# Expert layers: the gate and up products come out turned, and each chunk's down product stands directly behind the next chunk's turn

## The chip, the cores and the metric

The kernel runs on one core of one Trainium2 chip. The metric is the device time of one execution in microseconds (us). Before the change it is 2023.94 us, the median of 3 runs (2023.17 to 2025.63).

## The reference, cut to what matters

The program is a chain of two transformer blocks in float32 over 512 tokens of width 1024. The change touches one part of the second block, the routed expert layer, which runs twice (DEPTH = 2):

```python
g_p, g_idx = lax.top_k(g_prob, 1)                       # one of 4 groups for each token
top_p, top_i = lax.top_k(jax.nn.softmax(e_sel, axis=-1), TOP_K)   # 2 of its 4 experts
...
def step(acc, xs):
    wg, wu, wd, cw = xs                                 # 1024x256, 1024x256, 256x1024
    y = (jax.nn.silu(t @ wg) * (t @ wu)) @ wd
    return acc + y.astype(jnp.float32) * cw[:, None], None
```

There are 16 experts. Each token needs 2 of them, so 512 tokens give 1024 rows of expert work in a layer.

## The kernel before, in words

Each layer sorts its token rows by expert and cuts them into chunks of 128 rows, every chunk with one expert. The number of chunks, n, is computed on the chip; with these inputs it is 16 in either layer. The engines walk over the chunks in loops with registers, four chunks in one pass of TensorE's and VectorE's loop.

For a chunk c the steps are these:

- `gather` (GpSimd, L1675) fetches its 128 token rows into `xg[b]`, b = c % 2.
- `turn_rows` (TensorE, L1841) turns them with 8 transposes into `psT`. ScalarE copies four blocks (L2170) and VectorE four (L2499) into `xgT[b]`, with scale and shift.
- `gate_up` (TensorE, L1860): 8 products, each with one block of `xgT` as the stationary operand (128x128) and one block of the expert's weights as the moving operand (512 columns: 256 of gate, 256 of up). The result in `psA[b]` has the tokens on the partitions. For chunk 0 it is `gate_up_first` (L1850), in two pieces around the turn of chunk 1.
- ScalarE takes the SiLU of the gate half (L2177), VectorE multiplies it by the up half into `hid[b]` (L2506).
- `turn_hidden` (TensorE, L1867) turns `hid` with 2 transposes into `psS`, and VectorE copies that into `hidT` (L2515).
- `down` (TensorE, L1875): 4 products of 512 columns with `hidT` as the stationary operand, into the two halves of `psO`.
- `output`: VectorE multiplies each half by a gate row into `ysb[b]` (L2522), and ScalarE issues the store of the 512 KB to `ys` (L2181). VectorE's first half waits until the store of the chunk before has landed (`y_stored`).

The order is written out by hand and is a software pipeline. In iteration c of its loop TensorE turns the rows of chunk c+2, turns the hidden rows of chunk c, makes gate and up of chunk c+1, and then down of chunk c. So SiLU and product of chunk c lie beside the down product of chunk c-1 and the turn of chunk c+2. For the last two chunks there are branches of their own: `last_gate` (L1895) and `last_up` (L1902) make gate and up as separate groups of 256 columns.

The expert weights (3 MB a chunk) lie in 4 buffers. The sync queue loads the weights of chunk c+4 when the second half of down of chunk c is done (L1582, L1583). A product in float32 shows in the trace as two weight loads and two matmul records, a transpose as one of each.

After the last chunk (`down` into `ylast`, L2528) TensorE adds the rows of the last chunk and the gathered rows of the others (L1948, L1956).

Of the kernel before, what the change touches and what calls it, by code (L numbers as in the profile page):

```python
# [15 lines left out]
NT, KD = S // P, D // P  # L16
# [1233 lines left out]
def second_block(nc, d, keep, stack, sems):  # L1250
# [70 lines left out]
    sg, hid, hidT = part(8192, 2, D_EXP), part(8704, 2, D_EXP), part(9216, 2, D_EXP)  # L1321
# [132 lines left out]
    ht_ready = per_layer("ht_ready")  # L1454
    ht_copied = per_layer("ht_copied")
# [102 lines left out]
    if True:  # L1558
# [162 lines left out]
        def _(pe):  # L1721
# [84 lines left out]
            def experts(l):  # L1806
# [37 lines left out]
                def gate_up_first(ks):  # L1844
                    if ks[0] == 0:
                        pe.wait_ge(gb_copied, (6, 8)[l])
                        pe.wait_ge(exp_loaded[l][0], 32)
                    for k in ks:
                        pe.wait_ge(xt_done[l][k // 4], k % 4 + 1)
                        m = nc.tensor.matmul(psA[:, 0, :], xgT[:, 0, k, :], gu_w[0][:, k, :],  # L1850
                                             start=(k == 0), stop=(k == KD - 1))
                    if ks[-1] == KD - 1:
                        m.then_inc(gu_ready[l], 1)

                def gate_up(c, b, w, use):
# [3 lines left out]
                    for k in range(KD):  # L1859
                        m = nc.tensor.matmul(psA[:, b, :], xgT[:, b, k, :], gu_w[w][:, k, :],  # L1860
                                             start=(k == 0), stop=(k == KD - 1))
                    m.then_inc(gu_ready[l], 1)

                def turn_hidden(c, b):
                    pe.wait_ge(hid_ready[l], c + 1)
                    for k in range(2):
                        m = nc.tensor.transpose(psS[:, b, tile(k)], hid[:, b, tile(k)], ident[:])  # L1867
                    m.then_inc(ht_ready[l], 1)

                def down(c, b, w):  # L1870
                    pe.wait_ge(ht_copied[l], c + 1)
                    for half in range(2):
                        pe.wait_ge(yc_copied[l], 2 * c + half + 1)
                        for k in range(2):
                            m = nc.tensor.matmul(psO[:, half, :], hidT[:, b, tile(k)],  # L1875
# [13 lines left out]
                def last_gate(c, b, w, use, ks):  # L1889
                    if ks[0] == 0:  # L1890
# [3 lines left out]
                    for k in ks:  # L1894
                        m = nc.tensor.matmul(psA[:, b, 0:D_EXP], xgT[:, b, k, :], gu_w[w][:, k, 0:D_EXP],  # L1895
                                             start=(k == 0), stop=(k == KD - 1))
# [1067 lines left out]
```

## Time and profile before

| | us |
|---|---|
| median of 3 runs | 2023.94 |
| the profiled execution, its own time | 2023.69 |
| its span, first to last instruction | 2022.0 |
| TensorE (PE) busy | 1977.7 (98%) |
| PE weight loads busy (beside the matmuls) | 1075.8 (53%) |
| VectorE busy | 762.4 (38%) |
| ScalarE busy | 561.9 (28%) |
| chunks' gate and up, L1860 | 196.9, 448 records |
| chunks' down, L1875 | 115.7, 256 records |
| hidden transposes, L1867 | 12.3, 64 records |

The two expert loops run from 1391 to 1563 us and from 1829 to 2001 us of the span. Busy time of TensorE is the union of its records, which overlap: a matmul record is longer than the distance to the next one. So the pace of a group is read from the starts: a row of the timeline gives the start of the first record, the time until the end of the last one, and their number.

### The profile page before, as it was taken

To read this page: it belongs to the slowest core of one execution; us is meant where nothing else is said; L and a number is where in the kernel's file an instruction comes from. 1 tells how busy PE (TensorE), PEld (TensorE's weight loads), DVE (VectorE), ACT (ScalarE), POOL (GpSimd) and SP (SyncE) were. 2 spreads that over 40 slices of the span, in tenths; PEclk is the share of its full clock that TensorE was granted. 3 is DMA by queue.
4 is the path that set the end of the run, shared out by engine and by line. 5 is a ranking of instruction groups with operands and counts; after the bars stand their busy time and mean duration, and the time that the engine had idled before them with its cause. 6 is when DMAs were issued, how large, how long until landed. Compare 5 with 4: busy or idle time off the path is not lost.

```text
span 2022.0 us, 25679 instructions
## 1 busy us (share of the span) xinstructions
PE 1977.7 (98%) x9120; PEld 1075.8 (53%) x9120; DVE 762.4 (38%) x1660; ACT 561.9 (28%) x1227; POOL 730.7 (36%) x1057
## 2 busy tenths in 40 slices
PE   9999999999999999999999999999999899989998
PEld 6545556655465455566554556545445444445444
DVE  1344433333202344333464638435322411334234
ACT  3234332215112343322152316422111311122110
POOL 1767676757575767676300121001101000001001
PEclk9999999999999999999999999999999999989999
DMA  7332434242355333433754220118996521139995
GB/s 289 113 123 84 161 105 152 89 177 102 133 177 165 142 122 123 141 115 109 276 215 163 78 83 1 64 38 325 386 368 227 222 83 42 63 132 363 368 366 201
DMA packets 74030, 337.95 MB, mean 167 GB/s; under 512 B 8712, under 2 KB 11206, under 8 KB 59334
## 3 DMA queue, kind: packets, MB, share of 16 engines
q1 hardware_dynamic: 41688, 216.98, 28.7%
q0 software_dynamic: 27920, 103.82, 14.6%
q10 hardware_dynamic: 4320, 15.73, 1.9%
q8 instruction: 71, 1.16, 0.2%
q14 instruction: 31, 0.25, 0.0%
HBM read 292.47 MB, written 44.04 MB: 166 GB/s over the span
## 4 chain that ended last, share of the span: by engine, by line
PE 91%; DVE 4%; DMA 2%; issue 2%; ACT 1%; DVEq 1%; PEldq 0%; SPq 0%; PEld 0%; ACTq 0%; POOLq 0%
PE psA L464 25%; PE psA L1730 10%; PE psA L456 9%; PE psA L1860 9%; PE psA L1767 6%; PE psA L627 5%; PE psSO L1875 5%; PE psT L443 3%; PE psA L505 3%; PE psSO L534 3%; PE psSO L544 2%; PE psT L1841 1%; DVE pool_mem L2707 1%; PE psSO L565 1%; PE psSO L600 1%
## 5 line engine op out<-in xcount | busy, mean ns | idle before, releaser
L464 PE MATMUL psA<-gB,pool_mem 128*128 128x512 f32 x1024 | 455.3, 597 | 0.0
L395 POOL TENSOR_TENSOR pool_mem<-pool_mem,cs 128x256 f32<-128x256 f32 x448 | 269.6, 635 | 125.6 <-DMA pool_mem<-in_mod_w 125.0
L464 PEld LDWEIGHTS psA<-gB,pool_mem 128*128 128x128 f32 x1024 | 189.5, 190 | 224.2 <-issue 224.2
L399 POOL TENSOR_TENSOR pool_mem<-pool_mem 128x256 f32<-128x256 f32 x336 | 248.9, 769 | 30.9 <-issue 22.9
L1730 PE MATMUL psA<-pool_mem 128*128 128x512 f32 (+1 forms) x528 | 210.4, 558 | 5.7 <-DVE pool_mem L2305 2.3
L1860 PE MATMUL psA<-pool_mem 128*128 128x512 f32 x448 | 196.9, 592 | 0.0
L456 PE MATMUL psA<-pool_mem,gB 128*128 128x256 f32 (+2 forms) x768 | 189.6, 403 | 1.6 <-ACT gB L797 1.6
L456 PEld LDWEIGHTS psA<-pool_mem,gB 128*128 128x128 f32 x768 | 143.9, 190 | 43.5 <-issue 7.1
L1730 PEld LDWEIGHTS psA<-pool_mem 128*128 128x128 f32 x528 | 100.5, 192 | 109.7 <-issue 99.5
L1681 POOL DMA_INDIRECT pool_mem<-xs_scratch,idx x4 | 3.9, 966 | 364.3 <-DVE idx L2439 363.7
L1860 PEld LDWEIGHTS psA<-pool_mem 128*128 128x128 f32 x448 | 82.9, 190 | 93.7 <-issue 93.7
L1875 PE MATMUL psSO<-pool_mem 128*128 128x512 f32 x256 | 115.7, 594 | 2.0 <-DVE pool_mem L2515 1.8
L1767 PE MATMUL psA<-pool_mem 128*128 128x512 f32 x256 | 113.9, 595 | 0.8 <-issue 0.8
L627 PE MATMUL psA<-pool_mem 128*128 128x512 f32 x256 | 111.9, 594 | 0.0
L2170 ACT ACTIVATE pool_mem<-psT,mT,amul 128x128 f32<-128x128 f32 x128 | 48.2, 457 | 217.0 <-DVE pool_mem L2522 103.2
L443 PEld LDWEIGHTS psT<-ident,pool_mem 128*128 128x128 f32 x624 | 74.0, 141 | 52.4 <-issue 44.6
L407 POOL DMA_DIRECT2D pool_mem<-in_mod_w x56 | 50.4, 904 | 127.4 <-issue 120.1
L996 DVE LOAD_MASK_SELECT pool_mem<-psA x48 | 0.7, 14 | 243.0 <-PE psA L464 243.0
L443 PE MATMUL psT<-ident,pool_mem 128*128 128x128 f32 x624 | 88.4, 274 | 3.5 <-DVE pool_mem L975 1.9
L2522 DVE TENSOR_TENSOR pool_mem<-psSO,gB 128x512 f32<-128x512 f32 x60 | 39.2, 687 | 137.8 <-DMA ys_scratch<-pool_mem 127.7
L1672 POOL COPY idx<-idx 128x1 int32 x28 | 6.6, 237 | 228.0 <-PE psT L1841 228.0
L852 ACT ACTIVATE pool_mem<-pool_mem,rl 128x512 f32<-128x512 f32 x128 | 84.7, 710 | 7.7 <-DVE rl L1039 7.6
(334 smaller groups left out, 2494.6 us busy)
## 6 DMA issues: line engine op xcount, KB each, us to landing
pool_mem<-in_w_gu SPq DMA_DIRECT2D x32, 2048.0 KB, 10.0
pool_mem<-in_mod_w POOLq DMA_DIRECT2D x56, 1024.0 KB, 7.8
pool_mem<-in_w_dn SPq DMA_DIRECT2D x32, 1024.0 KB, 13.6
pool_mem<-in_w_qk SPq DMA_DIRECT2D x24, 1024.0 KB, 4.9
ys_scratch<-pool_mem ACTq DMA_DIRECT2D x30, 512.0 KB, 9.8
ys_scratch<-pool_mem POOLq DMA_DIRECT2D x1, 12288.0 KB, 44.9
pool_mem<-in_odd_w_in SPq DMA_DIRECT2D x5, 2048.0 KB, 13.7
pool_mem<-in_w_out SPq DMA_DIRECT2D x4, 2048.0 KB, 8.4
```

Source lines behind the costliest of these rows:

```text
L395: nc.gpsimd.tensor_tensor(wm[:, b, k], wm[:, b, k], c_all[:, k].to_broadcast([P, MCH]), ALU.mult)
L399: nc.gpsimd.tensor_tensor(wm[:, b, k], wm[:, b, k], wm[:, b, n + k], ALU.add)
L443: m = nc.tensor.transpose(psT[:, e % 2, tile(i)], block_in, ident[:])
L456: m = nc.tensor.matmul(psA[:, n % 2, 0:cols], hT[:, k, tile(t)], w[:, k, :], start=(k == 0), stop=(k == KD - 1))
L464: m = nc.tensor.matmul(psA[:, n % 2, :], w(i), src[:, k, :], start=(i == 0), stop=(i == len(ks) - 1))
L505: m = nc.tensor.matmul(psA[32 * t:32 * t + 32, n % 2, 0:2 * P], around(hT_wide[:, k, :])[:, c, t], near_w[:, k, :], start=(k == 0), stop=( ...
L627: m = nc.tensor.matmul(psA[:, half, :], mixT[:, k, tile(t)], width(OUT_SLOT[half], 512)[:, k, :], start=(k == 0), stop=(k == KD - 1))
L852: nc.scalar.activation(prob[:, h, 0:keys], prob[:, h, 0:keys], ACT.Copy, scale=rl[:, h:h + 1]).then_inc(p_normed, 1)
L1730: m = nc.tensor.matmul(psA[:, n % 2, 0:width], lhs, rhs, start=(i == 0), stop=(i == len(pairs) - 1))
L1767: m = nc.tensor.matmul(psA[:, half, :], mixT[:, k, tile(t)], halves[half][0][:, k, :], start=(k == 0), stop=(k == KD - 1))
L1860: m = nc.tensor.matmul(psA[:, b, :], xgT[:, b, k, :], gu_w[w][:, k, :], start=(k == 0), stop=(k == KD - 1))
L1875: m = nc.tensor.matmul(psO[:, half, :], hidT[:, b, tile(k)], down_w[w][:, k, half * 512:half * 512 + 512], start=(k == 0), stop=(k == 1))
```

## The change

Four things are changed, all in the expert layers.

1. Gate and up come out turned. The weights become the stationary operand (`gu_w[w][:, k, tile(r)]`, 128x128) and the chunk's rows the moving one (`xgT[:, b, k, :]`, 128 columns). What were 8 products of 512 columns are now 4 quarters (two of gate, two of up) of 8 products of 128 columns, each quarter a group that sums over k. `hid` then has the hidden units on the partitions.
2. `turn_hidden` and VectorE's copy (`hidden_out`) are gone, with their two semaphores. `down` takes `hid` itself as the stationary operand.
3. On TensorE `down(c)` stands right behind `turn_rows(c+2)` and ahead of `gate_up(c+1)`. ScalarE and VectorE follow: `output(c)` stands ahead of `silu(c+1)` and `times_up(c+1)`.
4. Chunk 0 makes two quarters ahead of the turn of chunk 1 and two behind it, and the last two chunks follow the same pattern.

```diff
-                def gate_up_first(ks):
...
+                def quarter(out, w, b, r, ks=range(KD)):
+                    for i, k in enumerate(ks):
+                        m = nc.tensor.matmul(out, gu_w[w][:, k, tile(r)], xgT[:, b, k, :], start=(i == 0), stop=(i == KD - 1))
+                    return m
...
                 def gate_up(c, b, w, use):
                     for half in range(2):
                         pe.wait_ge(xt_done[l][half], c + 4)
                     pe.wait_ge(exp_loaded[l][w], 32 * use)
-                    for k in range(KD):
-                        m = nc.tensor.matmul(psA[:, b, :], xgT[:, b, k, :], gu_w[w][:, k, :],
-                                             start=(k == 0), stop=(k == KD - 1))
+                    for r in range(4):
+                        m = quarter(psA[:, b, tile(r)], w, b, r)
                     m.then_inc(gu_ready[l], 1)
 
-                def turn_hidden(c, b):
+                def down(c, b, w):
                     pe.wait_ge(hid_ready[l], c + 1)
-                    for k in range(2):
-                        m = nc.tensor.transpose(psS[:, b, tile(k)], hid[:, b, tile(k)], ident[:])
-                    m.then_inc(ht_ready[l], 1)
-
-                def down(c, b, w):
-                    pe.wait_ge(ht_copied[l], c + 1)
                     for half in range(2):
                         pe.wait_ge(yc_copied[l], 2 * c + half + 1)
                         for k in range(2):
-                            m = nc.tensor.matmul(psO[:, half, :], hidT[:, b, tile(k)],
+                            m = nc.tensor.matmul(psO[:, half, :], hid[:, b, tile(k)],
...
-                gate_up_first((0, 4, 1, 5))
+                gate_up_first((0, 1))
                 turn_rows(1, 1, 1)
-                gate_up_first((2, 6, 3, 7))
+                gate_up_first((2, 3))
...
                             with pe.If(c + 2 < n):
                                 turn_rows(c + 2, b, 2 * i + w // 2 + 2)
-                                turn_hidden(c, b)
+                                down(c, b, w)
                                 gate_up(c + 1, 1 - b, then, use)
-                                down(c, b, w)
...
                             with act.If(c + 2 < n):
                                 rows_out(c + 2, b)
+                                output(c, b)
                                 silu(c + 1, 1 - b)
-                                output(c, b)
...
                             with dve.If(c + 2 < n):
                                 rows_out(c + 2, b)
-                                hidden_out(c, b)
+                                output(c, b)
                                 times_up(c + 1, 1 - b)
-                                output(c, b)
```

On TensorE this is one iteration of the chunk loop in the second layer, before. L1841 is `turn_rows`, L1867 `turn_hidden`, L1860 `gate_up`, L1875 `down`; a number behind x counts calls in the kernel.

```order
L1867 MATMUL psSO<-ident,pool_mem 128x128 [waits hid_ready1]
L1867 MATMUL psSO<-ident,pool_mem 128x128
L1858 ISA [waits xt_done1_1,xt_done1_0]
L1860 MATMUL psA<-pool_mem 128x512 [waits exp_loaded1_0]
L1860 MATMUL psA<-pool_mem 128x512 x7
L1873 ISA [waits ht_copied1]
L1875 MATMUL psSO<-pool_mem 128x512 [waits yc_copied1]
L1875 MATMUL psSO<-pool_mem 128x512
```

The same place after the change, with the end of the turn of the rows (L1839) ahead of it; L1874 is `down`, L1844 a product of a quarter.

```order
L1839 MATMUL psT<-ident,pool_mem 128x128 [waits xt_done1_1]
L1839 MATMUL psT<-ident,pool_mem 128x128 x3
L1872 ISA [waits hid_ready1]
L1874 MATMUL psSO<-pool_mem 128x512 [waits yc_copied1]
L1874 MATMUL psSO<-pool_mem 128x512
L1872 REGISTER_ALU
L1874 MATMUL psSO<-pool_mem 128x512 [waits yc_copied1]
L1874 MATMUL psSO<-pool_mem 128x512
L1864 ISA [waits xt_done1_1,xt_done1_0]
L1844 MATMUL psA<-pool_mem 128x128 [waits exp_loaded1_0]
L1844 MATMUL psA<-pool_mem 128x128 x31
```

The wait for `hid_ready` has moved from two transposes to the down product, and the gate and up products (32 calls where there were 8) stand behind it instead of ahead.

On VectorE, the same iteration before. L2499 copies the turned rows, L2515 the turned hidden rows, L2506 makes `hid`, L2522 writes the output.

```order
L2499 TENSOR_SCALAR pool_mem<-psT,amul,mT 128x128 [waits xt_ready1_1]
L2499 TENSOR_SCALAR pool_mem<-psT,amul,mT 128x128 x3
L2515 COPY pool_mem<-psSO 128x256 [waits ht_ready1]
L2506 TENSOR_TENSOR pool_mem<-pool_mem,psA 128x256 [waits sg_ready1]
L2519 ISA
L2522 TENSOR_TENSOR pool_mem<-psSO,gB 128x512 [waits yc_half1_0,y_stored1]
L2522 TENSOR_TENSOR pool_mem<-psSO,gB 128x512 [waits yc_half1_1]
```

And after, where L2492 copies the turned rows, L2511 writes the output and L2499 makes `hid`:

```order
L2492 TENSOR_SCALAR pool_mem<-psT,amul,mT 128x128 [waits xt_ready1_1]
L2492 TENSOR_SCALAR pool_mem<-psT,amul,mT 128x128 x3
L2508 ISA
L2511 TENSOR_TENSOR pool_mem<-psSO,gB 128x512 [waits yc_half1_0,y_stored1]
L2511 TENSOR_TENSOR pool_mem<-psSO,gB 128x512 [waits yc_half1_1]
L2499 TENSOR_TENSOR pool_mem<-pool_mem,psA 128x256 [waits sg_ready1]
```

The copy is gone, and `hid` of the next chunk now stands behind the output, with its wait for the store (`y_stored`).

## Rows read from the trace of the kernel before

**Rows 1.** The page, the chain that ended last, shares by engine

```profile
PE 91%; DVE 4%; DMA 2%; issue 2%; ACT 1%; DVEq 1%; PEldq 0%; SPq 0%; PEld 0%; ACTq 0%; POOLq 0%
```

**Rows 2.** By stretch: busy PE, PEld, DVE, ACT, POOL, then clock, DMA share, GB/s

```profile
1391.00:1541.00 150.00, 149.68 (x454) 73.84 (x452) 47.12 (x118) 24.59 (x65) 14.46 (x24) 1.00 0.98 375
```

**Rows 3.** Timeline of PE, one chunk: start us, length us, engine line, xcount [idle before]

```profile
1528.05 1.04 PE L1841 MATMUL psT<-ident,pool_mem 128*128 128x128 f32 x8
1528.92 0.38 PE L1867 MATMUL psSO<-ident,pool_mem 128*128 128x128 f32 x2
1529.14 7.03 PE L1860 MATMUL psA<-pool_mem 128*128 128x512 f32 x16
1536.01 3.60 PE L1875 MATMUL psSO<-pool_mem 128*128 128x512 f32 x8
1539.44 1.04 PE L1841 MATMUL psT<-ident,pool_mem 128*128 128x128 f32 x8
```

**Rows 4.** Timeline of ACT and DVE behind the same gate and up products

```profile
1536.21 0.38 ACT L2177 ACTIVATE pool_mem<-psA 128x256 f32<-128x256 f32 x1 [1.10 <-PE psA L1860]
1536.63 0.42 DVE L2506 TENSOR_TENSOR pool_mem<-pool_mem,psA 128x256 f32<-128x256 f32 x1 [2.68 <-ACT pool_mem L2177]
```

**Rows 5.** Timeline of PE and PEld: products with few columns elsewhere in the kernel

```profile
1389.00 1.75 PEld L1886 LDWEIGHTS psSO<-pool_mem 128*128 128x128 f32 x15 [0.24 <-issue]
...
1672.96 2.01 PE L2120 MATMUL psA<-pool_mem,poolw 128*128 128x128 f32 x16
...
1672.96 0.83 PE L2120 MATMUL psA<-pool_mem,poolw 128*128 128x128 f32 x6
...
269.79 1.09 PE L544 MATMUL psSO<-pool_mem 128*64 128x128 f32 x16
```

**Rows 6.** Timeline of PE and DVE at the end of the first expert layer

```profile
1550.84 0.38 PE L1867 MATMUL psSO<-ident,pool_mem 128*128 128x128 f32 x2
...
1558.31 3.62 PE L1902 MATMUL psT<-pool_mem 128*128 128x256 f32 x16
...
1561.97 0.42 DVE L2511 TENSOR_TENSOR pool_mem<-pool_mem,psT 128x256 f32<-128x256 f32 x1 [5.35 <-PE psT L1902]
...
1562.92 0.42 DVE L2515 COPY pool_mem<-psSO 128x256 f32<-128x256 f32 x1 [0.53 <-PE psSO L1867]
...
1563.48 3.70 PE L1875 MATMUL psSO<-pool_mem 128*128 128x512 f32 x8 [0.59 <-DVE pool_mem L2515]
```

**Rows 7.** Timeline of PE and DVE at the start of the first expert layer

```profile
1380.73 1.36 DVE L2499 TENSOR_SCALAR pool_mem<-psT,amul,mT 128x128 f32<-128x128 f32 x4 [4.36 <-PE psT L1841]
...
1384.69 1.04 PE L1841 MATMUL psT<-ident,pool_mem 128*128 128x128 f32 x8
...
1390.70 1.07 PE L1841 MATMUL psT<-ident,pool_mem 128*128 128x128 f32 x8
...
1397.35 1.37 DVE L2499 TENSOR_SCALAR pool_mem<-psT,amul,mT 128x128 f32<-128x128 f32 x4 [0.64 <-issue]
...
1399.18 3.69 PE L1875 MATMUL psSO<-pool_mem 128*128 128x512 f32 x8 [0.32 <-DVE pool_mem L2515]
```

**Rows 8.** Timeline of ACT's DMA issues and DVE: stores, and outputs that wait for them

```profile
1403.80 0.40 ACTq L2181 DMA_DIRECT2D ys_scratch<-pool_mem  x1
...
1416.92 1.29 DVE L2522 TENSOR_TENSOR pool_mem<-psSO,gB 128x512 f32<-128x512 f32 x2 [5.21 <-DMA ys_scratch<-pool_mem]
...
1418.38 0.34 ACTq L2181 DMA_DIRECT2D ys_scratch<-pool_mem  x1
...
1429.21 1.29 DVE L2522 TENSOR_TENSOR pool_mem<-psSO,gB 128x512 f32<-128x512 f32 x2 [6.11 <-DMA ys_scratch<-pool_mem]
...
1841.61 0.36 ACTq L2181 DMA_DIRECT2D ys_scratch<-pool_mem  x1
...
1854.06 1.29 DVE L2522 TENSOR_TENSOR pool_mem<-psSO,gB 128x512 f32<-128x512 f32 x2 [4.54 <-DMA ys_scratch<-pool_mem]
```

**Rows 9.** DMA issues of the whole kernel: the shortest landing of a repeated transfer

```profile
macc_scratch<-pool_mem POOLq DMA_DIRECT2D x56, 128.0 KB, 2.1
```

More of the change, by code:

```diff
@@ L1319, in ygat @@
         return xm[:, 2 * t + i, :] if t < 2 else part(2 * D * (t - 2) + D * i, D)
-    sg, hid, hidT = part(8192, 2, D_EXP), part(8704, 2, D_EXP), part(9216, 2, D_EXP)
+    sg, hid = part(8192, 2, D_EXP), part(8704, 2, D_EXP)
     tab_at = 9728
@@ L1842, in turn_rows, with gate_up_first @@
                         m.then_inc(xt_ready[l][half], 1)
-                def gate_up_first(ks):
[L1845 to L1850, printed above, removed]
-                                             start=(k == 0), stop=(k == KD - 1))
-                    if ks[-1] == KD - 1:
+                def quarter(out, w, b, r, ks=range(KD)):
+                    for i, k in enumerate(ks):
+                        m = nc.tensor.matmul(out, gu_w[w][:, k, tile(r)], xgT[:, b, k, :], start=(i == 0), stop=(i == KD - 1))
+                    return m
+                def gate_up_first(quarters):
+                    for r in quarters:
+                        if r == 0:
+                            pe.wait_ge(gb_copied, (6, 8)[l])
+                            pe.wait_ge(exp_loaded[l][0], 32)
+                            for i, k in enumerate((0, 4, 1, 5, 2, 6, 3, 7)):
+                                pe.wait_ge(xt_done[l][k // 4], k % 4 + 1)
+                                m = nc.tensor.matmul(psA[:, 0, tile(0)], gu_w[0][:, k, tile(0)], xgT[:, 0, k, :],
+                                                     start=(i == 0), stop=(i == KD - 1))
+                        else:
+                            m = quarter(psA[:, 0, tile(r)], 0, 0, r)
+                    if r == 3:
                         m.then_inc(gu_ready[l], 1)
@@ L1893, in last_gate @@
                         pe.wait_ge(exp_loaded[l][w], 32 * use)
-                    for k in ks:
-                        m = nc.tensor.matmul(psA[:, b, 0:D_EXP], xgT[:, b, k, :], gu_w[w][:, k, 0:D_EXP],
-                                             start=(k == 0), stop=(k == KD - 1))
-                    if ks[-1] == KD - 1:
+                    m = quarter(psA[:, b, tile(r)], w, b, r)
+                    if r == 1:
                         m.then_inc(gu_ready[l], 1)
                 def last_up(b, w):
-                    for k in range(KD):
-                        m = nc.tensor.matmul(psT[:, b, 0:D_EXP], xgT[:, b, k, :], gu_w[w][:, k, D_EXP:],
-                                             start=(k == 0), stop=(k == KD - 1))
+                    for r in range(2):
+                        m = quarter(psT[:, b, tile(r)], w, b, 2 + r)
                     m.then_inc(gu_ready[l], 1)
```

17 lines of the change are left out of this document (4 added, 13 removed).

## The prediction, made before the changed kernel ran

> **What bounds the kernel now.** I read the chain that ended last first: 91% of it is TensorE [rows 1]. The busy time of the chunk loop comes next: in 150 us PE is busy 149.68, at the full clock (1.00, so 2.4 GHz), while DVE has 47 and ACT 25 [rows 2]. The DMA share is 0.98, so the transfers are close behind PE. The timeline of PE gives one chunk [rows 3]: turn of the rows 1528.05 to 1528.92, turn of the hidden rows to 1529.14, gate and up to 1536.01, down to 1539.44. That is 0.87 + 0.22 + 6.87 + 3.43 = 11.39 us without a gap. DVE and ACT are hidden wholly, so only what PE does and waits for counts.
>
> The pace of records comes from the same rows. The last record of a group is longer than the step to the next: 592 ns at 512 columns, about 273 at 128 (two transposes end 0.38 after their start, 0.11 apart). Gate and up: (7.03 - 0.592) / 15 = 0.429 us a record. Transposes: (1.04 - 0.273) / 7 = 0.110.
>
> **Gate and up in quarters.** 8 calls of 512 columns are 16 records; 32 calls of 128 columns are 64. Were only columns counted, 64 records at a quarter of 0.429 would cost the same 6.87. But each record now needs its own 128x128 weight load. L1886 has such loads under products of only 7 columns: (1.75 - 0.19) / 14 = 0.1114 us apart [rows 5] (one load lasts 0.19). L2120 has the very shape, 128x128 with 128 columns: its first six records give (0.83 - 0.275) / 5 = 0.111, all sixteen with a wait in their middle (2.01 - 0.275) / 15 = 0.116 [rows 5]. Bounds: 0.110, the pace of transposes, and 0.116. I take 0.1115: 64 x 0.1115 = 7.14, **+0.27 a chunk**. That L2120's products don't accumulate is the one difference; I see no reason for a price in it.
>
> **Turn of the hidden rows and the copy gone.** PE saves **0.22 a chunk** [rows 3]. The copy on DVE lay beside gate and up and gives nothing in the loop.
>
> **The down product behind the turn.** This is the new wait. Today gate and up of c end, and 3.43 us of down plus 0.87 of turns follow before hid(c) is needed. Now only the turn lies between. Let X be the start of the last record of gate and up. Hidden units: that record ends at X + 0.27; ACT starts 0.04 later (a record from 1535.58 ends at 1536.17, ACT at 1536.21), takes 0.38, DVE starts 0.04 later and takes 0.42 [rows 3, 4]. So hid is written at X + 1.15. The down product has two waits; where today it starts behind DVE's copy, DVE ends at 1563.34 and PE starts at 1563.48, 0.13 to 0.14 later [rows 6]. So down starts at X + 1.28. The turn fills X + 0.11 to X + 0.98. PE stands for **0.29 to 0.30 a chunk**. Bounds: none if ACT and DVE hid themselves, 0.5 if the hops were twice as long.
>
> After a wait down is also slower. Eight records last 3.60 in the stream and 3.69 to 3.70 behind a wait [rows 3, 6, 7], since the first weight load is in the open: **+0.10 a chunk**.
>
> Sum of a chunk: +0.27 - 0.22 + 0.29 + 0.10 = **+0.44, a chunk of 11.83**.
>
> **One layer.** From the turn of chunk 2 to the last down product today: 1563.48 - 1390.70 = 172.78 [rows 6, 7]. What changes in it:
> - Chunks 1 to 13: 13 x 0.44 = +5.7.
> - Chunk 0: down today waits for DVE, which is busy with routing weights ahead of rows_out(2) and the copy; down starts at 1399.18 with 0.32 idle, and the iteration takes 12.06 (the turn of chunk 15 starts at 1539.44; less 12 x 11.39 that is 12.06 after 1390.70). Now hid(0) is long ready: 0.87 + 3.43 + 7.14 = 11.44. **-0.6.**
> - Chunk 14 has no turn ahead of down, so the whole 1.28 - 0.11 = 1.17 shows, then 3.53 and 7.14: 11.84. Today 1550.84 to the end of the last up record's slot, 1558.31 + 16 x 0.2155 = 1561.76, is 10.92. **+0.9.**
> - Chunk 15: today from there to down 1.72, through product, turn, copy. Now X + 0.31 (the up record ends), product 0.42, hop 0.13: 0.86 - 0.11 = 0.75. **-1.0.**
>
> Together +5.0 a layer. At the head of the first layer the turn of chunk 1 starts at 1384.69 today, held up by products that began in the slow clock. Now the first quarter ends with the eighth copied block, near 1380.73 + 1.36 + 0.3 = 1382.4, and the second takes 1.8, so 1384.2, half a us earlier; 16 more records at 0.1115 instead of 0.107 take 0.15 to 0.2 back: -0.3. In the second layer I take nothing. **Both layers: 2 x 5.0 - 0.3 = +9.7.**
>
> **What stands behind the store.** hid(c+1) on DVE now stands behind output(c), which waits for the store of c-1, and SiLU(c+1) on ACT behind the issue of output(c)'s store. The first stores are slow: issued 1403.80, landed by 1416.92, 13.1 us; the second 10.8; the first of layer two 12.45 [rows 8]. Output(0) now runs behind rows_out(2) (1397.35 + 1.37, and 0.3 earlier), so its store goes at 1399.9 and lands at 1413.0. Output(1) then ends at 1414.3, the store's issue at 1414.8. SiLU(2) is due at 1413.8: turn of 2 at 1390.4, + 11.33 (X of chunk 1), + 11.83 + 0.31. About 1.0 late, and 0.3 more at the next chunk by the 10.8; in layer two some 0.4. **+1.7 together.** Bounds: nothing, if the store meets fewer loads, and rival three. Later there is room: a landing of 13.1 plus the 1.46 from output to issue is 14.6 against 11.83, but the rows of the second store (10.8) fit in with the 7.5 us that output may lag.
>
> The gathers behind the last chunk and the closing products start from the same points as today, relative to the last down; I take nothing. The weights of c+4 are released one gate and up earlier, while PE doesn't wait for weights today: nothing.
>
> Sum: 2023.69 (the profiled execution; 0.25 under the median) + 9.7 + 1.7 = 2035.1. I say **2035**.
>
> **Rivals.**
> First, not slower: the turned products run at the pace of transposes, 0.110, and hid is ready when the turn ends, which takes away the stall and the open load. Then a chunk has 64 x 0.110 - 6.87 - 0.22 = -0.05; chunk 0 has -0.7, chunk 14 -0.45 (3.43 + 7.04 against 10.92), chunk 15 -1.0, so 2 x (13 x -0.05 - 0.7 - 0.45 - 1.0) - 0.3 = -5.9, and 2018. It decides from a chunk of 11.39, that is from stall, open load and records' surplus of 0.22 together. For it: 64-wide weights come at (1.09 - 0.279) / 15 = 0.054 [rows 5], so loads can be faster. Against: those are half as wide and lie side by side, and ACT and DVE together take 0.8 of the 0.87 even without hops. Chance 4%. "TensorE: Matmul & The Clock Gate" of the Trainium skill, section "Back-to-back issue gap", gives about 81 ns a matmul in a stream of loads and products of 128 columns, which would make a chunk's 64 records 5.2 us, an estimate by that page; it stands on this rival's side, and the trace's 0.111 for this shape speaks against it.
>
> Second, PE's code. One pass of TensorE's loop (four chunks and their branches) grows by 24 calls in the main branch and as many in the branch of chunk 14, per chunk, each call two loads and two products. If code must be fetched again at loop ends and skips, PE stands. Nearest row: the shortest transfer, 2.1 us [rows 9]; once in each of the 8 passes +17, so 2052. Against: today nothing stands idle at any chunk's start. "Runtime: NRT & Kernel Launch" of the skill, section "Instruction fetch mechanics", says that a taken branch whose target isn't held forces a fetch ahead of execution, and gives TensorE room for 2048 instructions; by the calls a pass has 4 x (160 + 144 + 16) = 1280 loads and products (an estimate: two of each a product, one a transpose) and some branches, so it would still fit. Chance 8%.
>
> Third, the stores. If in the first four chunks of each layer every store takes the 13.1 us of the first, each chunk lasts 14.6: 8 x 2.8 = 22 in place of 1.7, so 2055. For it: the DMA share of 0.98, and loads that are now released sooner. Against: the landings fell from 13.1 to 10.8 in the same load, and a slower chunk asks for less. Chance 10%.
>
> **Numbers.** My forecast has 78%, its own range 2030 to 2041 (0.1 us a chunk either way for hop and pace, and the stores' bounds). The range to 2046 takes in a part of the third. A measurement tells about 0.2% (4 us) from no change. Slower: 95%; same 3%; faster 2%, half and half from the first rival and the foot of my range.
>
> **What would show it.** In the profile after: L1844 in groups of 64 records 0.1115 apart; a chunk of 11.83; PE idle some 0.3 before L1874, released by DVE's L2499, 26 times, and 1.2 twice; L2499 later than its SiLU + 0.04 only in the first two chunks of a layer. It is wrong if records come closer than 0.110 or further than 0.116, if PE doesn't wait there, or if gaps stand at other places (the turn, gate and up) or DVE's output holds hid up throughout.

## The result, and the profile after

The changed kernel takes 2044.65 us (median of 4 runs, 2043.11 to 2046.67); the kernel before takes 2023.56 us in the same session (4 runs, 2021.28 to 2025.63). The ratio is 1.0103 with a 95% interval of 1.0091 to 1.0116: slower by 21.1 us. The forecast was 2035, its own range 2030 to 2041, and the range with a part of a rival reached to 2046. So the sign held, and the measured time lies in the upper part that was left to a rival; the loss is nearly twice the 11 us of the forecast, and 8.7 us of it have no term in the sum.

The profiled execution after took 2043.11 us (span 2041.5), the one before 2023.69 (span 2022.0): 19.5 us of span to explain. The page first, engine totals and the shares of the chain, which answers to [rows 1]:

```profile
PE 1988.0 (97%) x10560; PEld 1196.7 (59%) x10560; DVE 753.1 (37%) x1628; ACT 561.6 (28%) x1227; POOL 730.7 (36%) x1057
...
PE 89%; DVE 4%; issue 2%; ACT 2%; DMA 1%; DVEq 1%; another core or an unknown queue 0%; SPq 0%; ACTq 0%; POOLq 0%
```

TensorE still sets the end. There is one new entry, "another core or an unknown queue": a wait for which the trace finds no releaser. ScalarE's closing copy at the end of layer 1, marked "remote" below, has it.

One chunk on PE (start us, length us, engine line, idle before in brackets), which answers to [rows 3]:

```profile
1530.28 1.04 PE L1839 MATMUL psT<-ident,pool_mem 128*128 128x128 f32 x8
1531.45 3.70 PE L1874 MATMUL psSO<-pool_mem 128*128 128x512 f32 x8
1534.98 7.31 PE L1844 MATMUL psA<-pool_mem 128*128 128x128 f32 x64
1542.12 1.04 PE L1839 MATMUL psT<-ident,pool_mem 128*128 128x128 f32 x8
```

Turn to turn is 11.84 to 11.86 us, 24 times in two layers. The 64 records take 1542.12 - 1534.98 = 7.14, down 3.53, and turn to down is 1.17 where the turn alone takes 0.87: the stall is 0.30. ACT and DVE in between (same columns) show the chain that the prediction wrote as X + 1.15:

```profile
1530.48 0.38 ACT L2170 ACTIVATE pool_mem<-psA 128x256 f32<-128x256 f32 x1 [9.90 <-PE psA L1844]
1530.90 0.42 DVE L2499 TENSOR_TENSOR pool_mem<-pool_mem,psA 128x256 f32<-128x256 f32 x1 [5.22 <-ACT pool_mem L2170]
```

The end of layer 1 is where the picture departs from [rows 6]. Before, DVE's two pieces of output and ACT's closing copy behind the last down product, which starts at 1563.48, and the first closing product:

```profile
1565.49 0.69 DVE L2528 TENSOR_TENSOR pool_mem<-psSO,gB 128x512 f32<-128x512 f32 x1 [2.15 <-PE psSO L1875]
...
1567.21 0.69 DVE L2528 TENSOR_TENSOR pool_mem<-psSO,gB 128x512 f32<-128x512 f32 x1 [1.02 <-PE psSO L1875]
...
1567.97 0.60 ACT L2202 ACTIVATE pool_mem<-psT 128x512 f32<-128x512 f32 x1 [9.07 <-PE psT L1932]
...
1568.70 3.69 PE L1948 MATMUL psSO<-pool_mem 128*128 128x512 f32 x8 [0.77 <-ACT pool_mem L2202]
```

After, PE, DVE and ACT in order of time:

```profile
1566.05 0.42 DVE L2504 TENSOR_TENSOR pool_mem<-pool_mem,psT 128x256 f32<-128x256 f32 x1 [6.47 <-PE psT L1844]
1566.61 3.69 PE L1874 MATMUL psSO<-pool_mem 128*128 128x512 f32 x8 [0.61 <-DVE pool_mem L2504]
...
1569.58 0.69 DVE L2517 TENSOR_TENSOR pool_mem<-psSO,gB 128x512 f32<-128x512 f32 x1 [3.11 <-PE psSO L1874]
...
1571.75 0.69 DVE L2517 TENSOR_TENSOR pool_mem<-psSO,gB 128x512 f32<-128x512 f32 x1 [1.47 <-PE psSO L1874]
...
1571.82 0.65 PE L1925 MATMUL psT<-ident,pool_mem 128*128 128x128 f32 x4 [1.52 <-issue]
...
1574.60 0.60 ACT L2195 ACTIVATE pool_mem<-psT 128x512 f32<-128x512 f32 x1 [11.75 <-remote]
...
1575.33 6.42 PE L1941 MATMUL psSO<-pool_mem 128*128 128x512 f32 x8 [2.86 <-ACT pool_mem L2195]
```

Read the three pairs of a PE row and what picks it up. Down starts at 1566.61; DVE picks up its first half 2.97 later, its second half 5.14 later (before: 2.01 and 3.73, at 1565.49 and 1567.21 behind 1563.48). The closing transposes start at 1571.82 and are written up as ended at 1572.47, but ACT, whose only wait is for them, starts at 1574.60 (before it started as they ended). PE's records start in their usual pace, 0.429 apart; their ends are modelled in the trace. What they signal comes late: by the trace's times of the semaphore updates, these three come 0.97, 1.42 and 2.10 behind the ends of their records, where before they come 0.01 to 0.02 behind. Nor is it only the message that is late. The closing transposes stand behind a `pe.drain()`, and they start 5.21 behind the start of down where 3.80 is usual, which is 1.4 more, as late as the signal of the second half (in tail_drained below both are 2.9 late in layer 1 and 2.2 in layer 2). So TensorE itself is done later than its records say, as far as the drain tells. From the start of the last down product to ACT's closing copy it is 7.99 us, 4.49 before. In layer 2 it is 7.31, and there the signal of the last up product is late too, by 0.65.

And then L1941 takes 6.42 for its 8 records (3.69 before). The windows (busy us of PE, PEld, DVE, ACT, POOL, then granted clock, DMA share, GB/s) say why:

```profile
1570.00:1575.00 5.00, 0.95 (x5) 0.42 (x4) 2.42 (x4) 0.40 (x1) 2.24 (x3) 0.90 0.95 353
1575.00:1580.00 5.00, 4.67 (x6) 2.09 (x7) 1.97 (x2) 1.68 (x3) 0.00 (x0) 0.50 1.02 401
...
2025.00:2030.00 5.00, 5.00 (x10) 2.12 (x9) 2.16 (x3) 0.00 (x0) 0.00 (x0) 0.70 0.23 93
```

PE worked 0.95 of the 5 us ahead of 1575, and ran the next stretch at 0.50 (1.2 GHz). Before, the same places have 1.00. "TensorE: Matmul & The Clock Gate" of the Trainium skill, section "What's actually happening", describes this as a clock that idling lowers and activity releases; the trace agrees, idle first, half clock behind it.

Where the 19.5 us are, piece by piece (differences of starts between the two traces; "turn 2" is the turn of the third chunk):

| stretch | before | after | difference |
|---|---|---|---|
| start to turn 2 of layer 1 | 1390.70 | 1388.43 | -2.27 |
| turn 2 to last down, layer 1 | 172.78 | 178.18 | +5.40 |
| last down to ACT's closing copy, layer 1 | 4.49 | 7.99 | +3.50 |
| closing copy to turn 2 of layer 2 | 260.58 | 262.86 | +2.28 |
| turn 2 to last down, layer 2 | 172.74 | 178.83 | +6.09 (0.65 of it a late signal) |
| last down to closing copy, layer 2 | 4.49 | 7.31 | +2.82 |
| closing copy to the end | 16.20 | 17.88 | +1.68 |

The first and the fourth lie in work that the change doesn't touch. Over all versions run here the first ends at 1388.4 to 1395.9, and the fourth takes 257.8 to 265.2 (gathers_late, which delays it, left out), with PE at half clock for 3.4 to 13.7 us ahead of each layer, in no order that follows the edits; I read them as scatter. One part of the fourth does belong to the change: it begins with the half clock of layer 1, and PE's next transposes start 12.14 behind ACT's closing copy, 9.41 before. What of these 2.7 us lasts to the end can't be told from the scatter. What is left: 5.40 + 5.44 = 10.8 us of loop where 10.0 was forecast, and **6.97 us of late signals and 1.7 us of half clock at the end, 8.7 together, which the forecast put at nothing**.

### The profile page after: what moved, and what is told of

It reads as the page before. It is cut to its first block, busy times and chain, and to the rows that moved or that the text cites. A ratio compares the mean times of both kernels' runs of the same rounds, so it can differ in the third digit from the quotient of the medians.

```text
span 2041.5 us, 28519 instructions
## 1 busy us (share of the span) xinstructions
PE 1988.0 (97%) x10560; PEld 1196.7 (59%) x10560; DVE 753.1 (37%) x1628; ACT 561.6 (28%) x1227; POOL 730.7 (36%) x1057
## 4 chain that ended last, share of the span: by engine, by line
PE 89%; DVE 4%; issue 2%; ACT 2%; DMA 1%; DVEq 1%; another core or an unknown queue 0%; SPq 0%; ACTq 0%; POOLq 0%
PE psA L464 24%; PE psA L1844 11%; PE psA L1728 9%; PE psA L456 9%; PE psSO L1874 6%; PE psA L1765 5%; PE psA L627 5%; PE psT L443 3%; PE psA L505 3%; PE psSO L534 3%; PE psSO L544 2%; DVE pool_mem L2694 1%; PE psSO L565 1%; PE psSO L600 1%; PE psT L1497 1%
## 5 line engine op out<-in xcount | busy, mean ns | idle before, releaser
L1844 PEld LDWEIGHTS psA<-pool_mem 128*128 128x128 f32 x1952 | 223.0, 192 | 14.4 <-issue 14.4
L1844 PE MATMUL psA<-pool_mem 128*128 128x128 f32 x1952 | 223.4, 275 | 0.0
L1728 PEld LDWEIGHTS psA<-pool_mem 128*128 128x128 f32 x528 | 99.3, 190 | 107.8 <-issue 100.3
L1874 PE MATMUL psSO<-pool_mem 128*128 128x512 f32 x256 | 118.1, 604 | 7.5 <-DVE pool_mem L2499 2.0
L1765 PE MATMUL psA<-pool_mem 128*128 128x512 f32 x256 | 113.9, 595 | 0.8 <-issue 0.8
L627 PE MATMUL psA<-pool_mem 128*128 128x512 f32 x256 | 111.9, 594 | 0.0
L2170 ACT ACTIVATE pool_mem<-psA 128x256 f32<-128x256 f32 x32 | 12.3, 383 | 291.3 <-PE psA L1844 291.3
L816 ACT ACTIVATE pool_mem<-psA 128x256 f32<-128x256 f32 x32 | 12.3, 383 | 257.9 <-PE psA L456 257.9
## 6 DMA issues: line engine op xcount, KB each, us to landing
pool_mem<-in_w_dn SPq DMA_DIRECT2D x32, 1024.0 KB, 13.9
```

What stands on the lines that cost most here:

```text
L627: m = nc.tensor.matmul(psA[:, half, :], mixT[:, k, tile(t)], width(OUT_SLOT[half], 512)[:, k, :], start=(k == 0), stop=(k == KD - 1))
L1728: m = nc.tensor.matmul(psA[:, n % 2, 0:width], lhs, rhs, start=(i == 0), stop=(i == len(pairs) - 1))
L1765: m = nc.tensor.matmul(psA[:, half, :], mixT[:, k, tile(t)], halves[half][0][:, k, :], start=(k == 0), stop=(k == KD - 1))
L1844: m = nc.tensor.matmul(out, gu_w[w][:, k, tile(r)], xgT[:, b, k, :], start=(i == 0), stop=(i == KD - 1))
L1874: m = nc.tensor.matmul(psO[:, half, :], hid[:, b, tile(k)], down_w[w][:, k, half * 512:half * 512 + 512], start=(k == 0), stop=(k == 1))
```

## The experiments

Each row gives the two layers, us. "Late" adds up by how much two stretches exceed their usual length: from the start of the last up record to DVE's product (0.33, with 256 columns 0.42) and from the last down to the closing copy (4.49); "beside" counts the last up product's records that start behind the first packet of the closing gathers.

| version | chunk | turn 2 to last down | beside | late |
|---|---|---|---|---|
| before | 11.39 | 172.8, 172.7 | 0, 0 | 0, 0 |
| changed | 11.85 | 178.2, 178.8 | 8, 9 | 3.5, 3.5 |
| changed_again | 11.85 | 178.3, 179.6 | 8, 8 | 3.7, 3.6 |
| old_order | 11.46 | 171.7, 171.8 | 0, 0 | 0, 0 |
| old_order_fill | 11.46 | 171.8, 171.8 | 0, 0 | 0, 0 |
| tail_turned | 11.39 | 171.7, 171.7 | 0, 0 | 0, 0 |
| tail_straight | 11.46 | 171.8, 171.8 | 2, 2 | 1.5, 0 |
| tail_unturned | 11.85 | 178.9, 178.9 | 3, 3 (of 256 columns) | 0, 0 |
| order_only | 13.3 and more | 214.9, 211.7 | 3, 3 (of 256 columns) | 0, 0 |
| tail_split | 11.85 | 176.9, 176.9 | 0, 0 | 0, 0 |
| gathers_late | 11.85 | 178.2, 178.2 | 0, 0 | 0, 0 |
| gathers_behind_up | 11.85 | 178.2, 178.2 | 0, 0 | 0, 0 |
| tail_drained | 11.85 | 179.7, 179.8 | 11, 12 | 4.1, 3.3 |
| split_long | 11.85, one of 13.9; in layer 2 11.5 to 18.7 | 183.7, 223.5 | 24, 24 | 1.2, 1.1 (and 2.9 beside code fetch) |

### First round: form or order?

**old_order**, the turned products alone:

```diff
-                                down(c, b, w)
                                 gate_up(c + 1, 1 - b, then, use)
+                                down(c, b, w)
```

(and `silu`, `times_up` ahead of `output` again, and at a layer's end down between the two gate parts.)

> Turned 128-column products and no hidden turn, as in the changed kernel, but the down product stands behind the next chunk's products again, as before the change (on TensorE, VectorE and ScalarE). Priced from the two traces: per chunk +0.27 us for 64 records 0.1115 apart, -0.22 for the two hidden turns that go, no stall: 11.44 us a chunk, +1.3 us over 26 chunks. Theory F (the form of the closing products makes the signals of TensorE come late and lets its clock drop at the end of each layer, 4 to 5 us a layer): about 2034 us, and the closing copy of ScalarE starts some 2 us behind the closing transposes. Rival O (that loss belongs to the order, the stalls ahead of the down products): about 2025 us and no late signals.

Measured 2025.81 us (10 runs); ratio to before 1.000 (0.999 to 1.001). One chunk on PE:

```profile
1521.32 1.04 PE L1839 MATMUL psT<-ident,pool_mem 128*128 128x128 f32 x8
1522.20 7.31 PE L1844 MATMUL psA<-pool_mem 128*128 128x128 f32 x64
1529.34 3.60 PE L1874 MATMUL psSO<-pool_mem 128*128 128x512 f32 x8
1532.78 1.04 PE L1839 MATMUL psT<-ident,pool_mem 128*128 128x128 f32 x8
```

11.46, no gap: turned products cost 0.07 a chunk net (0.05 expected), but the first chunk and the layer's end give back more, and a layer from turn 2 to the last down is 1.0 shorter than before (171.8 for 172.8). In the total nothing of the form can be told. The order costs 11.85 - 11.46 = 0.39 a chunk: the stall of 0.30 and the weight load in the open. No signal is late, so the rival O got its number, for a reason that had yet to be found.

**tail_unturned**: the changed kernel with the last chunk of each layer as before (256-column products, hidden turn, copy).

> The changed kernel, but only the last chunk of each layer is computed as before the change: 256-column gate and up products, a hidden turn and its copy ahead of the last down product. That puts 1.0 us (turn 0.44, copy 0.53) back on the path of each layer. Theory F (form of the closing products): the 4 to 5 us a layer at its end go, 2044.7 - 9 + 2 = about 2037.5 us. Rival O (the order of the loop): about 2046.5 us, the late signals stay.

Measured 2036.54 us (4 runs), ratio 1.0055 (1.0038 to 1.0071). The late signals are gone and with them 8.1 us against the changed kernel, though the longer path costs 0.7 in layer 1. That is theory F's number.

**tail_turned**: the kernel before with only the last chunk turned.

> The kernel before, but only the last chunk of each layer is computed turned: 32 gate and 32 up records of 128 columns, no hidden turn for it, its down product reads hid directly. Saves 1.0 us a layer on the path. Theory F: +4 to 5 us a layer at its end, 2023.6 + 9 - 2 = about 2030.5 us, with TensorE at half clock for the first closing products. Rival O: about 2021.7 us, no late signals.

Measured 2024.84 us (10 runs), ratio 0.9999 (0.9989 to 1.0008), no late signals. Here F is wrong: the same 32 + 32 closing records, and nothing is late. It saves 1.1 a layer in the loop, but nothing of it shows in the total; in its trace the stretch between the layers is 3.8 longer.

**order_only**: 512-column products and the hidden turn kept, down ahead of gate and up.

> The kernel before with 512-column products and the hidden turn kept, but the down product stands ahead of the next chunk's products. Its wait then holds hid, the hidden turn (0.44) and its copy (0.42 and two signals of 0.1): about 1.05 us of stall a chunk, chunk 12.4 us, +27 us over 26 chunks. Theory F: no late signals at the end of a layer, about 2052 us. Rival O: another 8 us there, about 2060 us.

Measured 2103.67 us (4 runs), ratio 1.0381 (1.036 to 1.0401). No late signals, so the order alone doesn't bring them. But the price was badly underestimated: a chunk takes 13.3, not 12.4. DVE and PE in one chunk:

```profile
1455.53 0.42 DVE L2505 TENSOR_TENSOR pool_mem<-pool_mem,psA 128x256 f32<-128x256 f32 x1 [6.59 <-ACT pool_mem L2176]
...
1456.01 0.44 PE L1867 MATMUL psSO<-ident,pool_mem 128*128 128x128 f32 x2
...
1456.58 1.37 DVE L2498 TENSOR_SCALAR pool_mem<-psT,amul,mT 128x128 f32<-128x128 f32 x4 [0.63 <-PE psT L1841]
...
1457.86 0.41 DVE L2514 COPY pool_mem<-psSO 128x256 f32<-128x256 f32 x1
1458.41 2.00 PE L1875 MATMUL psSO<-pool_mem 128*128 128x512 f32 x2 [1.96 <-DVE pool_mem L2514]
```

The hidden turn is over at 1456.45, but its copy stands on DVE behind four copies of the next rows and starts at 1457.86. I had counted the copy's length and not its queue. PE waits 1.96, and its clock falls to half in several chunks. So what makes the changed order affordable at all is that the turned products need no hidden turn.

### Second round: the straight run, or the gathers beside it?

Neither form nor order alone brings the late signals, both together do. **tail_split** puts one thing back in the changed kernel, down of the last chunk but one between the gate parts:

```diff
-                                    down(c, b, w)
-                                    for r in range(2):
-                                        last_gate(c + 1, 1 - b, then, use, r)
+                                    last_gate(c + 1, 1 - b, then, use, 0)
+                                    down(c, b, w)
+                                    last_gate(c + 1, 1 - b, then, use, 1)
```

> The changed kernel with one thing put back at the end of each layer: the down product of the last chunk but one stands between the two 16-record gate parts of the last chunk (as before the change), so that its 64 closing records are no longer one straight run behind it. By itself this hides that down product's wait, about 0.9 us a layer. Theory S (the straight run of 64 closing records makes TensorE's last signals late): last down to ScalarE's closing copy is 4.5 us again instead of 8.0 and 7.3, and 2044.7 - 1.8 - 8 = about 2035 us. Rival L (the loop's order, with its stalls, makes them late): 8.0 and 7.3 stay, about 2043 us.

Measured 2035.91 us (4 runs), ratio 1.0049 (1.0034 to 1.0065); 4.49 in both layers. The number and the signals are those of theory S, but so are they of any cause that the place of down changes.

**tail_straight**: the old order in the loop, the changed kernel's order at the end (down, then 64 records in one run).

> The turned products with the old order in the loop, but at the end of each layer the order of the changed kernel: down of the last chunk but one, then the 64 closing records in one run. Costs the wait ahead of that down product, about 0.9 us a layer. Theory S (the straight run makes the last signals late): 2025.8 + 1.8 + 8 = about 2035.5 us, last down to ScalarE's closing copy 7 to 8 us. Rival L (it is the loop's order): about 2027.5 us and 4.5 us.

Measured 2024.02 us (median of 10 runs, 2022.09 to 2035.23), ratio 1.0009 (0.9996 to 1.0023): neither number. The run of 64 is there, and one layer of two is late, by 1.5:

```profile
1562.92 3.69 PE L1874 MATMUL psSO<-pool_mem 128*128 128x512 f32 x8 [0.59 <-DVE pool_mem L2504]
...
1566.72 0.65 PE L1925 MATMUL psT<-ident,pool_mem 128*128 128x128 f32 x4
...
1568.89 0.60 ACT L2195 ACTIVATE pool_mem<-psT 128x512 f32<-128x512 f32 x1 [9.71 <-PE psT L1925]
```

The transposes end at 1567.37 by the trace, ACT starts 1.5 later. (The wait of 0.9 that I expected ahead of down isn't there either: in this order the down product of the chunk before covers it.)

**gathers_late**: the changed kernel, GpSimd's eight closing gathers held until TensorE has drained.

> The changed kernel, but GpSimd's 8 closing gathers wait until TensorE has drained, so that no gather and no load stands beside the last gate, up and down products. They then end some 8 to 9 us later in each layer: about 2044.7 + 16 = 2061 us. Theory G (the late signals come from the traffic beside the closing records): last down to ScalarE's closing copy 4.5 us. Theory S or L (density of the records or the order, whatever the traffic): 7 to 8 us as in the changed kernel.

Measured 2054.13 us (one run, 7 less than expected), 4.49 in both layers. With the densest run of records and no gather beside it, nothing is late. The window over the last down product of layer 1:

```profile
1573.40:1577.20 3.80, 3.70 (x8) 1.44 (x8) 0.74 (x2) 0.00 (x0) 0.00 (x0) 1.00 0.00 0
```

So the gathers' traffic is needed. But tail_split has it too, at 0.87 and 268 GB/s over its last down product:

```profile
1567.60:1571.40 3.80, 3.70 (x8) 1.44 (x8) 0.69 (x1) 0.00 (x0) 2.88 (x4) 1.00 0.87 268
```

What differs is what the traffic meets first. In tail_split the first packet of the gathers moves at 1567.75, behind the last up record (1566.81). In the changed kernel the store of chunk 14 leaves 5.97 us ahead of the last up record, in tail_split 4.18; the gathers follow it 3.5 later in both, so in the changed kernel they start 1.8 sooner, and 8 up records start beside their packets.

**old_order_fill**, an attempt at a better version: three products nobody reads ahead of the first turn of layer 1.

> The turned products in the old order, and three idle-filling 512-column matmuls whose result nobody reads, ahead of the first chunk's turn of layer 1, where TensorE stands still for 2.8 us and its clock falls to half right behind it (3.4 to 6.8 us at half clock so far). If the fill holds the clock: about 1.7 to 3.4 us less, 2025.8 - 2.5 = about 2023 us. Rival (the clock falls all the same or the fill delays the turn): 2025.8 or 1 us more.

Measured 2023.07 us (11 runs), ratio 0.9993 (0.9984 to 1.0002). No difference that can be told; in its trace PE runs at half clock for 10.2 us there all the same, from 1369.7.

### Third round: the pause, the repeat, and the overlap

**tail_drained**: one `pe.drain()` between the last gate and the last up records.

> The changed kernel with one more instruction: TensorE drains between the last chunk's 32 gate records and its 32 up records, so that the 64 closing records are two runs of 32 with a pause of 0.2 to 0.5 us between them. Order, form and traffic stay. Theory S' (late signals need the one straight run beside the gathers): last down to ScalarE's closing copy 4.5 us in both layers, about 2044.7 + 0.8 - 8 = 2037.5 us. Rival P (they come by the phase of that stretch against something else, or by the place of the down product): 7 to 8 us stay in at least one layer, about 2045 us.

Measured 2048.61 us (4 runs), ratio 1.0109 (1.0089 to 1.0129); 7.42 and 6.68, and the last up product's signal 1.1 late in both layers. Theory S' falls: the run is broken, and no less is late (4.1 and 3.3). The pause moved the records 0.4 later against the gathers, and 11 and 12 stand beside them.

**changed_again**: the changed kernel once more.

> The changed kernel once more, word for word, to see whether a second profiled execution has the late signals at the same place. If they stand: 8.0 and 7.3 us from the last down to ScalarE's closing copy again, about 2044.7 us. If they come and go by chance: 4.5 us in one of the layers, and times some 4 us apart among the runs.

Measured 2043.97 us (4 runs, 2043.67 to 2045.19), ratio 1.0092 (1.0074 to 1.0109). 8.07 and 6.69, up's signal 0.1 and 1.4 late: 3.7 and 3.6 together, in both layers, as in the first profile (3.5 and 3.5). It is no chance of one execution. How it divides between up, down and transposes shifts.

**gathers_behind_up** moves one wait and nothing on TensorE:

```diff
                 for t in range(NT):
-                    if t == 2:
+                    if t == 0:
                         pool.wait_ge(gu_ready[l], n + 1)
```

> The changed kernel with one wait moved: GpSimd's closing gathers, of which so far only those of the third and fourth row tile waited for the last up product, all wait for it. Order and form of TensorE's work stay, 64 straight closing records included, and the last down product still has the full traffic beside it; but no 128-column record has a gather's packet beside it any more (8 or 9 of them in the changed kernel). Theory W (late signals come when 128-column records run beside the gathers' packets: in the traces so far 0 records beside them gave 0.0 us, 2 gave 1.5 or 0.0, 8 or 9 gave 3.5 to 3.7, 11 or 12 gave 3.3 to 4.1): last down to ScalarE's closing copy 4.5 us in both layers. The gathers start about 3 us later, which the end of a layer waits for in part: about 2044.7 - 7 + 3 = 2041 us. Rival (order or straight run, wherever the gathers are): 7 to 8 us stay, and the total is 2044.7 + 3 to 6.

Measured 2040.06 us (4 runs), ratio 1.0082 (1.0065 to 1.0098); 4.49 in both layers, as theory W asked. The end of layer 1:

```profile
1570.02 3.69 PE L1874 MATMUL psSO<-pool_mem 128*128 128x512 f32 x8 [0.59 <-DVE pool_mem L2504]
1570.27 0.94 POOL L1708 DMA_INDIRECT pool_mem<-ys_scratch,slots  x1 [45.18 <-PE psT L1844]
...
1572.04 0.69 DVE L2517 TENSOR_TENSOR pool_mem<-psSO,gB 128x512 f32<-128x512 f32 x1 [2.15 <-PE psSO L1874]
...
1573.76 0.69 DVE L2517 TENSOR_TENSOR pool_mem<-psSO,gB 128x512 f32<-128x512 f32 x1 [1.03 <-PE psSO L1874]
1573.83 0.65 PE L1925 MATMUL psT<-ident,pool_mem 128*128 128x128 f32 x4
...
1574.51 0.60 ACT L2195 ACTIVATE pool_mem<-psT 128x512 f32<-128x512 f32 x1 [8.23 <-PE psT L1925]
```

The same 64 records in one run, the same order, and every signal on time: 2.02, 3.74, 0.68. The gathers start beside the last down product now. The overlap with the up records is gone, and 4.6 us of the changed kernel's time (3.9 of changed_again's) with it, net of the later gathers. The intervals of the ratios still touch, so it is the traces that decide here, not the times.

**split_long**: tail_split with its last up product computed twice, to bring the overlap back in another way.

> The variant with the last down but one between the two gate parts, which showed no late signals, with its last up product computed twice in a row (the second overwrites the first with the same numbers): 32 more 128-column records a layer, +3.6 us each on the path, some 20 of them beside the gathers' packets. Theory W: late signals return, 3.5 us or more a layer between the last up record and ScalarE's closing copy: 2035.9 + 7.1 + 6 to 9 = about 2050 us. Rival (straight run behind the down product, or the loop's order): none, 2035.9 + 7.1 = 2043 us.

Measured 2088.49 us (4 runs), ratio 1.0305 (1.0288 to 1.0323): neither number, and mostly for another reason. In layer 1 the signal of the last up product is 1.2 late with 24 records beside the gathers, the rest on time. So overlap brings late signals back, as W says, but not in proportion to the records, as I had expected it to. The loop of layer 1 is as ever but for one stop of 2.3 in the turn at 1431, marked "issue". In layer 2 the loop falls apart. PE at the head of chunks with such a stop:

```profile
1896.66 0.68 PE L1839 MATMUL psT<-ident,pool_mem 128*128 128x128 f32 x2 [6.40 <-issue]
1899.28 1.44 PE L1839 MATMUL psT<-ident,pool_mem 128*128 128x128 f32 x6 [1.94 <-issue]
...
1926.86 1.47 PE L1839 MATMUL psT<-ident,pool_mem 128*128 128x128 f32 x8 [2.24 <-issue]
...
1958.79 0.68 PE L1839 MATMUL psT<-ident,pool_mem 128*128 128x128 f32 x2 [6.73 <-issue]
```

PE stands at the head of a chunk for 1.9 to 6.7 us with "issue" as the reason: the profile shows nothing that it waits for. The instruction queue of split_long's page points to the code:

```profile
q8 instruction: 107, 1.75, 0.3%
```

The changed kernel has 76, the kernel before 71. The packets are 16 KB each, and 28 of those of split_long fall between 1891.8 and 2066.3, in the later passes of layer 2's loop, where the changed kernel has none; from turn 2 to the last down this layer takes 223.5 where layer 1 takes 183.7. After the loop the closing transposes start 2.9 later than usual behind down. Both halves of down signal on time there, and packets of code fall at 2066.3 and 2067.6, so I count this as code fetch and not as a late signal; it isn't tested. The only edit against tail_split is 32 records and their loads in each of the loop's four end branches, code that runs once a layer. That is the forecast's second rival, alive one step further on. "Runtime: NRT & Kernel Launch" of the Trainium skill, section "Instruction fetch mechanics", says that a taken branch to code that isn't held forces a fetch before execution goes on; the trace agrees, with 1.9 to 6.7 us a time. Its figure of 2048 instructions for TensorE would by my count of loads and products (an estimate: 4 x 320 = 1280 in the changed kernel, 4 x 384 = 1536 here, branches and register work not counted) have left room here as well.

## Why the prediction was right, and where not

The sum was right for the loop, and the total stayed in the stated range by luck: the last two terms below missed by 1.7 us one way and 8.7 the other, and the measured 2044.65 is outside the forecast's own 2030 to 2041.

- **Records 0.1115 apart, +0.27 a chunk**: right; 7.14 in the changed kernel and in old_order.
- **No hidden turn, -0.22**: right; old_order's chunk is 11.46 for 11.44 by the terms.
- **Stall 0.29 to 0.30 and the open load 0.10**: right; the order's price is 0.39, and the stall reads 0.30. The chain X + 1.15 built from [rows 3, 4] and the hop from [rows 6] came out to 0.02 us.
- **A chunk of 11.83, a layer +5.0**: measured 11.85 and +5.40 and +5.44 (without the late signal). The rest is mostly the 0.02 a chunk and the first chunk, which gives back 0.5 where 0.6 was counted.
- **Stores, +1.7**: this step failed. Its term was read from landings of 13.1 and 10.8 us [rows 8]; what happened is this (ACT's DMA issues, outputs and SiLUs of the changed kernel):

```profile
1397.83 0.40 ACTq L2174 DMA_DIRECT2D ys_scratch<-pool_mem  x1
...
1407.33 1.29 DVE L2511 TENSOR_TENSOR pool_mem<-psSO,gB 128x512 f32<-128x512 f32 x2 [4.97 <-DMA ys_scratch<-pool_mem]
1408.78 0.34 ACTq L2174 DMA_DIRECT2D ys_scratch<-pool_mem  x1
1411.98 0.38 ACT L2170 ACTIVATE pool_mem<-psA 128x256 f32<-128x256 f32 x1 [9.92 <-PE psA L1844]
```

  Everything up to here is 2.0 earlier than reckoned, as turn 2 itself came at 1388.4; behind turn 2 the store leaves as forecast (9.4 for 9.5). But it lands in 9.5, not in 13.1, so the store of output(1) is issued 3.2 us ahead of SiLU(2), which waits for PE alone. Layer 2 has 10.9. In every chunk but the last of each layer SiLU starts 0.31 behind the start of the last record of its product. The term was 0, its lower bound.
- **"The gathers behind the last chunk and the closing products start from the same points as today, relative to the last down; I take nothing"**: this is the step that failed most, a term put at nothing: 7.0 us of late signals and 1.7 of half clock (and the 2.7 behind layer 1, as far as they last). Its premise was wrong in the first place. Down of chunk 14 moved ahead of 64 records, so its store, and the gathers behind it, begin sooner relative to the last records: the first packet at 1564.87 with the last up record at 1565.72 (before: 1561.87 behind 1561.55). That could have been read from the order: the prediction itself counted chunk 14 anew for PE and forgot what its output releases.
- The two failed steps have opposite signs. The range held only because it reached toward the third rival, slow stores, and that rival had nothing in it.
- The first rival (2018) and the third (2055) didn't happen; the second (code fetch) didn't happen in the changed kernel, whose instruction packets in layer 2's loop end with the first pass, at 1886.4.

What is shown: the order costs 0.39 us a chunk, some 10 us in the two loops, since old_order takes just that away. And the early start of the closing gathers sets the lateness off. In the 14 layer ends in which no record of the last up product stood beside the gathers' packets, nothing was late; in the 10 in which 128-column ones did, 9 were; and moving one wait of GpSimd, with TensorE untouched, took it away in both layers.

What stays open: whether the overlap with the up records is what counts. In the versions with a turned last chunk, every layer end that has it also has the gathers' first packet ahead of the last down product, and none of the others has. In six of the nine late ends the signal of the up product was itself at least 0.65 late, before down had started, which speaks for the up records. 3 records of 256 columns beside the gathers did nothing (four layer ends), but these ends also have a hidden turn between up and down. Nor are the packets told apart from GpSimd's issuing of the gathers, which moves with them. How either makes TensorE late is not shown. The amount doesn't grow with the overlap (8 records 3.5, 24 records 1.2), and the last down product, which has 512 columns, is late as well. In the four layer ends of the changed kernel's two traces the sum is 3.5 to 3.7, spread differently each time, which looks like one debt paid late; the other versions have 1.1 to 4.1, so that is a reading, not a result.

## What to carry to other kernels

When a product is moved ahead, follow its output as far as the last transfer that it releases, and look at what stands beside that transfer afterwards, not only at the engine's own order. A chain of two short operations behind a long stream, priced from the trace with its hops, gives the stall to a few hundredths; but count the queue in which each of them stands, as order_only shows (2.0 of wait for 0.4 of work). And code that runs once but lies inside a loop still takes room: a branch taken once a layer made another branch, taken every chunk, wait.

## What the runs showed of the hardware beyond what I expected

- TensorE can signal 0.1 to 3 us behind what its records say, with the starts of the records in pace; here this came only where 128-column fp32 records stood beside incoming gathers. A wait marked "remote", a DVE operation that starts 0.9 late behind a product of known length, or transposes that start 1.4 late behind a drain, is how it shows.
- Half clock comes on top of a late signal: 2.9 us of waiting from 1572.5 were followed by 6.8 us at half clock in layer 1, which cost 2.7 up to the next transposes, and 2.2 us by 3.4 in layer 2, of which 1.7 reached the end.
- Code fetch can stop TensorE: the changed kernel, with an estimated 1280 loads and products in the loop, has no instruction packet in layer 2's later passes; at 1536 there was one stop in layer 1, and in layer 2 stops of 1.9 to 6.7 us a time, 39.8 us more than in layer 1.
- Turning fp32 products so that weights change every 128 columns costs little when all loads hide: 7.14 for 6.87 us, with a load every 0.1115 us.
